# Weight units of 1 MB laid out as two blocks of half rows: 256 rows of 4096 bytes in place of 128 rows of 8192

### What does this kernel compute?

```python
h = layer_norm(h)
proj = h @ w_in                      # (2048) x (cb cc cx q k v g a1 ga gb), 18448 columns
conv_out, conv_new = short_conv(cc * cx, conv_state, conv_w)
y_a = cb * conv_out
o, gla_new = gla_sequence(q, k, v, log_sigmoid(a1 @ w_a2 + b_a2) / 16, gla_state, n_lead)
m = sigmoid(ga) * y_a + sigmoid(gb) * (rms_norm(o) * gn_w * silu(g))
h = layer_norm(ALPHA * h + m @ w_o)          # w_o 2048 x 2048
f = square(relu(h @ w1)) @ w2                # w1 2048 x 8192, w2 8192 x 2048
h = layer_norm(ALPHA * h + f)
```

### Which lines change?

The array of shared weight units is stored as [unit, half, partition, 1024] in place of [unit, partition, half, 1024]. The 1 MB of a unit stays one contiguous block of memory, and one transfer with the same destination. In it, what a partition receives was one run of 8192 bytes and is now two runs of 4096 bytes that lie 512 KB apart. For the last unit each half is now one contiguous block of 512 KB. The two units of a core's own columns (`w_vs`) stay as they were. The array is rearranged on the host ahead of the launch.

```diff
@@ load_unit
-                source = w_vs[j, :, :, :] if kind == "VS" else w[SHARED_OF[kind, j, i], :, :, :]
+                source = w_vs[j, :, :, :] if kind == "VS" else w[SHARED_OF[kind, j, i], :, :, :].rearrange("h p x -> p h x")
                 to = raw[:, n % PLACES, :, :]
                 if n == len(UNITS) - 1:
                     sp.dma_start(to[:, 0, :], source[:, 0, :]).then_inc(landed[n % PLACES], 16)
                     sp.dma_start(to[:, 1, :], source[:, 1, :]).then_inc(last_landed, 16)
...
@@ weight_units
-    out = np.empty((len(SHARED), P, 2, HALF), np.float32)
+    out = np.empty((len(SHARED), 2, P, HALF), np.float32)
 
     def tile(a):
-        return a.reshape(2, -1, P, a.shape[1]).transpose(2, 0, 1, 3).reshape(P, 2, HALF)
+        return a.reshape(2, -1, P, a.shape[1]).transpose(0, 2, 1, 3).reshape(2, P, HALF)
```

### What did one profiled run look like?

One profiled execution on the slowest core, in us unless ns is written; L12 is line 12 of the kernel. 1 busy time (PEld: TensorE's weight loads), 2 busy tenths in 40 slices (PEclk: granted clock), 3 DMA queues, 4 the chain that ended last, 5 costly groups with the idle time before them and its releaser, 6 DMA issues.

```text
span 909.9 us, 8119 instructions; the slowest of 8 cores (904.5 to 909.9 us)
## 1 busy us (share of the span) xinstructions
PE 699.2 (77%) x3386; PEld 268.7 (30%) x3386; DVE 148.7 (16%) x339; ACT 131.8 (14%) x231; POOL 17.7 (2%) x37
## 2 busy tenths in 40 slices
PE   5778898999999998867867776667666656665665
PEld 3224654565554332211222221122212111111111
DVE  5541154333331001210100210000000000000002
ACT  2153424322112221100110000000000000000000
POOL 2000000000000000100100000000000000000000
PEclk9998899999999999999999999999999999999998
DMA  8999999999999999999999999999999999999991
GB/s 255 337 339 332 339 333 335 333 331 335 336 337 330 331 335 340 315 321 328 326 326 334 337 337 330 339 335 340 335 330 340 340 334 331 339 341 334 327 337 63
DMA packets 42803, 295.67 MB, mean 325 GB/s; under 512 B 4901, under 2 KB 5686, under 8 KB 7824
## 3 DMA queue, kind: packets, MB, share of 16 engines
q1 hardware_dynamic: 41248, 290.24, 95.6%
q0 software_dynamic: 1520, 4.92, 1.5%
HBM read 292.45 MB, written 2.69 MB: 324 GB/s over the span
## 4 chain that ended last, share of the span: by engine, by line
DMA 71%; PE 22%; DVE 3%; SPq 2%; ACT 1%; issue 1%; ACTq 0%; DVEq 0%
DMA raw<-in_w 71%; PE dbank L608 11%; PE dbank L666 3%; PE dbank L667 2%; PE dbank L668 2%; SPq L535 1%; DVE w_lo L1112 1%; PE tbank L730 1%; PE g L807 1%; ACT w_hi L886 1%; PE g L654 0%; PE g L791 0%; PE g L787 0%; DVE dec L1211 0%; ACT dec L944 0%
## 5 line engine op out<-in xcount | busy, mean ns | idle before, releaser
L608 PE MATMUL dbank<-raw,x_own 128*38 128x512 f32 x832 | 200.1, 610 | 26.5 <-DMA raw<-in_w 25.7
L608 PE MATMUL dbank<-raw,hid 128*36 128x512 f32 x512 | 123.6, 605 | 66.1 <-DMA raw<-in_w 66.1
L608 PE MATMUL dbank<-raw,act_s 128*38 128x512 f32 x512 | 124.2, 605 | 62.2 <-DMA raw<-in_w 61.6
L608 PEld LDWEIGHTS dbank<-raw,x_own 128*38 128x38 f32 x832 | 46.6, 116 | 139.2 <-issue 99.7
L1052 ACT ACTIVATE y_all<-dbank 102x512 f32<-102x512 f32 (+1 forms) x49 | 29.2, 596 | 311.0 <-PE dbank L608 309.9
L608 PEld LDWEIGHTS dbank<-raw,hid 128*36 128x36 f32 x512 | 27.0, 113 | 156.9 <-DMA raw<-in_w 78.2
L608 PEld LDWEIGHTS dbank<-raw,act_s 128*38 128x38 f32 x512 | 27.3, 115 | 144.9 <-DMA raw<-in_w 66.1
L666 PE MATMUL dbank<-big,w_hi 128*128 128x278 f32 x160 | 50.0, 313 | 9.3 <-DVE w_lo L1112 9.3
L667 PE MATMUL dbank<-big,w_hi 128*128 128x278 f32 x160 | 48.9, 306 | 0.0
L668 PE MATMUL dbank<-big,w_lo 128*128 128x278 f32 x160 | 48.9, 305 | 0.0
L608 PE MATMUL dbank<-raw,m_s 128*36 128x512 f32 x128 | 30.6, 597 | 13.6 <-DMA raw<-in_w 13.6
(11 more groups left out here) (246 smaller groups left out, 453.5 us busy)
## 6 DMA issues: line engine op xcount, KB each, us to landing
raw<-in_w SPq DMA_DIRECT2D x271, 1024.0 KB, 32.3
raw<-in_w_vs SPq DMA_DIRECT2D x2, 1024.0 KB, 28.6
z<-in_s POOLq DMA_DIRECT2D x4, 512.0 KB, 11.7
out_gla_s<-z POOLq DMA_DIRECT2D x4, 512.0 KB, 10.5
x_pre<-in_x_pre SPq DMA_DIRECT2D x4, 480.0 KB, 10.3
raw<-in_w SPq DMA_DIRECT2D x2, 512.0 KB, 27.6
x_own<-in_x_own SPq DMA_DIRECT2D x1, 304.0 KB, 3.4
out_y<-on SPq DMA_DIRECT2D x4, 72.0 KB, 1.7
```

The costliest lines, as they stand in the source:

```text
L608: ins = nc.tensor.matmul(bank[at:at + n, :], tokens[:, kt, :], raw[:, unit % PLACES, half, kk * SLAB:(kk + 1) * SLAB], start=kt == kk, sto ...
```

### How fast was the old version?

| | before |
|---|---|
| median of 3 runs | 916.52 us (913.28 to 919.02) |
| profiled execution | 911.71 us |
| its span, slowest core | 909.9 us (other cores from 904.5) |
| TensorE busy | 699.2 us (77%) |
| VectorE, ScalarE busy | 148.7 us, 131.8 us |
| moved by DMA | 295.67 MB, mean 325 GB/s |
| chain that ended last | DMA 71%, TensorE 22% |

### Did it help?

Change in run time: +2.0%.

| | before | after |
|---|---|---|
| median | 913.28 us (5 runs, 910.65 to 919.02) | 935.5 us (5 runs, 928.51 to 937.4) |
| ratio | | 1.0197, 95% interval 1.0149 to 1.0245 |
| profiled execution, its span | 911.71 us, 909.9 us | 936.55 us, 934.7 us |
| DMA, mean over the span | 325 GB/s | 316 GB/s |

What follows compares the result with a forecast made beforehand. The prediction took the weight stream, at 333 to 335 GB/s, to bound the kernel. The added packets' cost was to hide and later issues to delay nothing: 916.5 us + 0 = about 917 us, range 900 to 938 us.

Steps and rivals of the forecast that it cites:

- the likeliest case: Whole kernel: the change adds 0 on the path, about 917 us; within 1% was given a chance of 0.5.
- What bounds the kernel: Weight stream, 30 to 880 us: DMA engines busy 0.99 to 1.00 at 333 to 335 GB/s; only the rate matters.
- The added rows: Shared weight units: 8 more data packets for each unit on each engine, about 2,170 on each engine over the run.
- Their cost hides: DMA engines in full flow: some 30 ns of fixed cost for each packet hides behind limits the cores share; sum 0.
- The slower side: Weight stream: packet cost uncovered, 22 us per 10 ns, or far rows served worse; 938 us; slower by over 1%, chance 0.27.
- Issuing costs SyncE more, but delays nothing: SyncE's queue: it waits 553 + 81 us for free places and units land 32 us after issue, so later issues delay nothing.

### Why the time fell inside the range and the likeliest case failed

The main cause of the measured 2% is the number of rows. Each row that a partition receives travels as a packet of its own, and each packet costs about 9 ns besides the time for its bytes, also when the engines are busy all the time. The kernel is fed by a stream of 284 MB of shared weights; with twice the rows that stream ran at 327 to 329 GB/s where it had run at 333 to 335, with the DMA engines as busy as before. Leaving the memory layout alone and cutting the rows to 4096 bytes in the core's own buffer gave about the same loss (930.82 against 911.97 us, ratio 1.0198, where the change has 1.0197), and cutting them to 2048 bytes in the same way gave 968.74 us, 1.062 of the kernel before.

- *What bounds the kernel: the weight stream, so that only a change of the rate matters.* Right. With 4096-byte rows cut in the core's own buffer the rate went from 333 to 326 GB/s up to 430 us, from 332 to 325 up to 600 us and from 335 to 329 up to 860 us. Over these 830 us that is worth 8.6 + 3.7 + 4.7 = 17 us; 19 us were measured. Rows of 2048 bytes, at 313 GB/s, are worth 848 us (the 271 units at 335 GB/s) x (335 / 313 - 1) = 60 us; 57 us were measured.
- *The added rows number about 2,170 on each engine.* Right: the packets of the hardware queue rose by 34,688, which is 2,168 on each of 16 engines.
- *Their cost hides, because lone 4096-byte packets took 164 ns where full flow left 194 ns for each 4096 bytes; sum 0, about 917 us.* This step failed. It compared a small packet in an idle system with a large packet in a busy one, and took the effect of the load for room in which a cost could hide. A program that does nothing but load weight units, in phases that differ only in the size of the rows, has both sizes at the end of a phase, where the engines run nearly alone. Its last packets, first of a phase of 8192-byte rows (107 to 109 us), then of one of 4096-byte rows (216 to 218 us):

```profile
DMA packets 35, 0.19 MB, mean 94 GB/s; under 512 B 12, under 2 KB 12, under 8 KB 12
q1 hardware_dynamic: 35, 0.19, 22.5%
...
DMA packets 92, 0.33 MB, mean 164 GB/s; under 512 B 12, under 2 KB 12, under 8 KB 92
q1 hardware_dynamic: 92, 0.33, 40.1%
```

  That is at most 16 x 2000 ns x 0.225 / 23 = 313 ns for 8192 bytes and at most 16 x 2000 ns x 0.401 / 80 = 160 ns for 4096, so 320 ns for two. The trace also keeps the duration of every packet: here each of the 23 took 309 ns and each of the 80 took 159 ns. So two small packets are no cheaper than one large one even alone; they cost 2 x 159 - 309 = 9 ns more. The same durations from the kernels in full flow (600 to 860 us, all cores):

| bytes in a row | median of a packet | mean of a packet | mean for 8192 bytes |
|---|---|---|---|
| 8192 (before) | 309 ns | 387 ns | 387 ns |
| 4096 (after) | 159 ns | 198 ns | 2 x 198 = 396 ns |
| 2048 (adjacent in memory) | 84 ns | 105 ns | 4 x 105 = 421 ns |

  The three medians lie on one line: 75 ns for each 2048 bytes and 9 ns for the packet. Even in full flow 65% of the 8192-byte packets took 309 ns to within 5 ns, while 19% took more than one and a half times that. The difference between mean and median, the wait that the load adds, is 78 ns for 8192 bytes in long rows, 2 x 39 ns in rows of 4096 and 4 x 21 ns in rows of 2048: it did not shrink as packets were added, so their cost was not hidden in it. Added to each engine, 2,168 packets x 9 ns = 20 us; 19 us were measured with 4096-byte rows adjacent in memory. The rates give 7 to 8 ns for each added packet of 4096 bytes, and 9 ns with rows of 2048.
- *The slower side: each 10 ns left uncovered for an extra packet is 22 us, 938 us.* This side case came true in its mechanism, with 9 ns in place of 10. Only because the range was drawn out to it does 935.5 us lie inside, and that the two numbers come so near is in part luck: the prediction started from 916.5 us, where the five executions of the kernel before have a median of 913.28 us, and in three of the five executions after the core that ended last had a lower clock than most (below). The other half of this case, that memory serves rows 512 KB apart less well, did not show: rows adjacent and rows 512 KB apart ran alike, 330 and 331 GB/s in the program that only loads.
- *Issuing costs SyncE more, but delays nothing.* Right. An issue held the queue for about 3 us and units landed 23 us after their issue in place of 32, but the DMA engines stayed busy all the time, and the kernel with 8192-byte rows and 8 places in the ring of weight units in place of 11 landed them at 23.2 us too and kept 337 GB/s.

Of the 935.5 us some is not the row count. In the profiled execution (936.55 us) cores 2 and 3 had a mean granted clock of 0.80 from 30 to 430 us (1.00 is 2.4 GHz, 0.50 the lower level of 1.2 GHz; such a mean mixes stretches of both), and TensorE, busy for 387 of these 400 us on core 2, set the pace there. In the three longest executions (935.5 to 937.4 us) the core that ended last had a mean clock of 0.85 to 0.94 and took 933.7 to 935.6 us, while the cores at 0.95 or more ended at 921.8 to 928.1 us. The other two executions took 928.51 and 930.02 us, 15 and 17 us over the 913.28 us of the kernel before, and the kernel with adjacent 4096-byte rows took 929.91 to 933.35 us. A lower mean clock did not always cost time: cores 0 and 1 of the profiled execution, at 0.86, ended at 927.5 and 928.1 us. Whether the slower stream makes the lower clock more frequent stays open; an execution with 8192-byte rows and 8 places had it too (0.82 on two cores, 935 us).

The 9 ns belong to the packet and not to the load: they are in the durations of lone packets and in the medians of full flow alike. Which part of the path spends them no run here separates. The Trainium skill, "DMA: Bandwidth & Descriptors", section "Why small descriptors are slow (HBM only)", names a fixed overhead of about 3 cycles for each packet inside the engine; with the 850 MHz of its section "Where 436 GB/s comes from" an estimate by that page is 3.5 ns. The runs here agree that there is a fixed part; its size, 9 ns by the durations and 7 to 10 ns by the rates, is two to three times that.

### What carries over to other kernels?

Where a stream from memory sets the time, keep the contiguous run of a partition as long as the tile allows, on both sides: a break in the core's own buffer cost about as much as one in memory (930.82 against 911.97 us with the memory layout untouched). Price a change of the row size by packets added on each engine times about 9 ns (7 to 10 ns by the rates here), and check it against the rate in full flow; that two runs lie far apart in one block was worth nothing measurable. Compare packet times only between stretches with the same load: a small lone packet beside a large one in full flow hides the very cost that is looked for. And look at the median beside the mean: a mean of 387 ns for 8192 bytes looked as if every packet were held up, while most took the 309 ns that they take alone.

### What was not expected of the hardware?

- A busy share of 1.00 of the DMA engines does not hide a cost for each packet: the share stayed at 1.00 while the rate fell from 335 to 329 to 313 GB/s with rows of 8192, 4096 and 2048 bytes.
- In full flow the load did not slow all packets alike: with 8192-byte rows 65% took 309 ns to within 5 ns, as alone, and 19% took more than one and a half times that, 1% even more than 1 us.
- With shorter rows less was on its way at once: with 11 places a unit landed 32.6 us after its issue with 8192-byte rows (600 to 860 us), 23.1 to 23.2 us with 4096 and 17.5 us with 2048. That landing after 23.2 us did not lower the rate was seen with 8 places and 8192-byte rows (337 GB/s); for 17.5 us no run shows it.
